# One decoder step: y's put-back products in halves of float32r, and w1 and w3 loaded in another row order

**Profiler page.** One profiled execution on the slowest core, in us unless ns is written; L12 is line 12 of the kernel. 1 busy time (PEld: TensorE's weight loads), 2 busy tenths in 40 slices (PEclk: granted clock), 3 DMA queues, 4 the chain that ended last, 5 costly groups with the idle time before them and its releaser, 6 DMA issues.

```text
span 912.7 us, 16502 instructions
## 1 busy us (share of the span) xinstructions
PE 854.4 (94%) x5331; PEld 649.3 (71%) x5331; DVE 550.4 (60%) x1052; ACT 459.3 (50%) x785; POOL 166.5 (18%) x214
## 2 busy tenths in 40 slices
PE   6579999999999999999979999999999999999996
PEld 3468988898898888899869997774444344443474
DVE  2676778778787877878786552374333252343465
ACT  2466687777768677877893331174111111111163
POOL 0033335242443525153310000002000000000000
PEclk9969899999989999999979999989999999999998
DMA  8137273835628283554719513985999999999801
GB/s 222 47 78 189 74 213 87 215 93 134 189 69 231 79 216 95 157 153 107 222 56 284 174 47 93 332 306 205 396 391 397 392 395 394 393 396 392 301 1 52
DMA packets 208602, 188.53 MB, mean 207 GB/s; under 512 B 8000, under 2 KB 166392, under 8 KB 208568
## 3 DMA queue, kind: packets, MB, share of 16 engines
q1 hardware_dynamic: 206116, 186.53, 63.9%
q10 hardware_dynamic: 2452, 1.57, 0.7%
HBM read 176.88 MB, written 11.21 MB: 206 GB/s over the span
## 4 chain that ended last, share of the span: by engine, by line
PE 73%; DVE 9%; ACT 8%; issue 6%; DMA 1%; DVEq 1%; ACTq 0%; SPq 0%
PE bank L1844 13%; PE bank L1877 6%; PE bank L1525 6%; PE bank L1526 5%; PE bank L1529 5%; PE bank L1801 5%; PE bank L1897 3%; PE bank L1731 3%; PE bank L1795 3%; PE bank L1707 3%; PE bank L1600 3%; PE bank L1696 2%; PE bank L1702 2%; PE bank L1594 2%; ACT cv L759 1%
## 5 line engine op out<-in xcount | busy, mean ns | idle before, releaser
L1525 PE MATMUL bank<-h_hi,whi 128*128 128x288 f32 x640 | 187.3, 316 | 3.7 <-DVE h_lo L1046 2.1
L1526 PE MATMUL bank<-h_lo,whi 128*128 128x288 f32 x640 | 181.6, 306 | 0.0
L1417 DVE TENSOR_TENSOR xT<-xT,bank 128x288 f32<-128x288 f32 x128 | 51.0, 450 | 140.3 <-PE bank L1801 140.1
L1525 PEld LDWEIGHTS bank<-h_hi,whi 128*128 128x128 f32 x640 | 127.0, 199 | 10.8 <-issue 6.8
L1526 PEld LDWEIGHTS bank<-h_lo,whi 128*128 128x128 f32 x640 | 127.0, 198 | 0.9
L1053 DVE TENSOR_TENSOR wlo<-wb,whi 128x1024 fp32r<-128x1024 f32 x82 | 107.1, 1308 | 27.4 <-ACT whi L728 20.0
L728 ACT ACTIVATE whi<-wb 128x1024 fp32r<-128x1024 f32 x82 | 86.9, 1061 | 28.4 <-PE bank L1529 15.1
L1529 PE MATMUL bank<-h_hi,wlo 128*128 128x288 f32 x640 | 98.8, 297 | 0.0
L1529 PEld LDWEIGHTS bank<-h_hi,wlo 128*128 128x128 f32 x640 | 90.8, 191 | 0.1
L978 ACT ACTIVATE Gs<-bank 128x512 f32<-128x512 f32 x16 | 9.6, 597 | 131.4 <-PE bank L1844 131.4
L1877 PE MATMUL bank<-wb,a_T 128*64 128x512 f32 x256 | 58.5, 598 | 0.0
(11 more groups left out here) (392 smaller groups left out, 1616.4 us busy)
## 6 DMA issues: line engine op xcount, KB each, us to landing
wb<-in_w SPq DMA_DIRECT2D x80, 1024.0 KB, 13.8
wb<-in_w_in SPq DMA_DIRECT2D x80, 512.0 KB, 4.1
wb3a<-in_w SPq DMA_DIRECT2D x16, 1024.0 KB, 13.7
arena<-in_state_ssd SPq DMA_DIRECT2D x16, 512.0 KB, 6.1
out_new_ssd_s<-arena SPq DMA_DIRECT2D x16, 512.0 KB, 6.0
wb<-in_w_br_ssd SPq DMA_DIRECT2D x16, 512.0 KB, 6.0
wb<-in_w_br_lru SPq DMA_DIRECT2D x8, 512.0 KB, 5.6
wb<-in_w_out SPq DMA_DIRECT2D x8, 512.0 KB, 4.3
```

Source lines behind the costliest of these rows:

```text
L1417: v.tensor_tensor(xT[:, p + 4 * h, :], xT[:, p + 4 * h, :], BACK[2 * (p % 2) + h][:, 0:T], ALU.add).then_inc(cmb_done.sem, 1)
L1525: mm(bP[i % 2][:, 0:T], hi, h_hi[:, k, :], start=(k == 0), stop=False)
L1526: mm(bP[i % 2][:, 0:T], hi, h_lo[:, k, :], start=False, stop=False)
```

**Old kernel.**

| | us |
|---|---|
| median of 3 runs | 911.96 (908.06 to 912.42) |
| the profiled execution, its own time | 914.82 |
| its span in the profile | 912.7 |
| PE busy in the span | 854.4 (94%) |
| DVE busy | 550.4 (60%) |
| ACT busy | 459.3 (50%) |
| all put-back products (L1801, x272), sum of durations | 46.2 |

**Computes.**

```python
def hier_moe(h, w_rg, b_rg, w_re, b_re, w1, w3, w2):
    bsz, L, D = h.shape
    t = h.reshape(bsz * L, D)
    ...            # a group of 4, then the two best of its 4 experts: weights w, experts e_id
    combine = jnp.sum(jax.nn.one_hot(e_id, N_EXPERTS, dtype=jnp.float32) * w[..., None], axis=1).astype(h.dtype)
    out = jnp.zeros_like(t)
    for e in range(N_EXPERTS):          # 16 experts, w1 and w3 1024 x 512, w2 512 x 1024
        act = jax.nn.silu(t @ w1[e]) * (t @ w3[e])
        out = out + (combine[:, e:e + 1] * act) @ w2[e]
    return out.reshape(bsz, L, D)
```

**Patch.** Three things change. First, `back` holds only zeros and ones and is float32r; the combine weight of each slot (`w_slot`, one column) is formed by a product and a reduction on VectorE and multiplied in when y leaves PSUM. Second, y leaves PSUM as two float32r tensors, `y_hi` (rounded, by ScalarE) and `y_lo` (what is left, by VectorE), and a put-back is a sum of single-pass products of both: 16 products per step in place of 8 of float32. Third, w1 and w3 are laid out with row p*8+k on partition p, so that a transfer takes 8 KB in one piece from each partition's part of HBM in place of four pieces of 2 KB; the tokens' rows get the same order by the transposes, which write PSUM with a step of 8 elements. On VectorE the third `combine` of a step moves behind the making of `back`.

```diff
--- before.py
+++ after.py
@@ -198,6 +198,9 @@
         rb = sb("rb", [1, 20])
         u = sb("u", [P, T])
         rr = sb("rr", [P, T])
+        over_ii = ExitStack()
+        y_lo = over_ii.enter_context(nc.sbuf_tensor("y_lo", [P, 512], F32R))
+        over_ii.close()
         ii = sb("ii", [P, T])
         TT = sb("TT", [P, T])
         aS = sb("aS", [P, T])
@@ -243,10 +246,14 @@
         hlastR = sbe("hlastR", [TB, D], F32R)
         pick = sbe("pick", [TB, 3, SB], F32R)
         eA = sbe("eA", [TB, 3, SB])
-        back = [sbe(f"back{i}", [P, T]) for i in range(2)]
+        over_back = ExitStack()
+        back_f = over_back.enter_context(nc.sbuf_tensor("back_f", [P, T], F32))
+        over_back.close()
+        back = [sbe(f"back{i}", [P, T], F32R) for i in range(2)]
         a_T = sbe("a_T", [P, FC, S])
         sg_T = sbe("sg_T", [P, FC, S])
-        y_sb = sbe("y_sb", [P, 512])
+        y_hi = sbe("y_hi", [P, 512], F32R)
+        w_slot = sbe("w_slot", [P, 1])
         Gs = sbe("Gs", [P, 512])
         AB = sbe("AB", [P, 2, 3])
         ABs = sbe("ABs", [P, 2, 3])
@@ -329,6 +336,7 @@
         ABrow = ybf[:, 0:576].rearrange("p (i t) -> p i t", i=2)
         WABrow = ybf[:, 576:1152].rearrange("p (i t) -> p i t", i=2)
         backt = ybf[:, 1152:1440]
+        slot_w = ybf[:, 1152:1728]
         yrow = yb[:, :, :].rearrange("p a b -> p (a b)")[:, 0:3072].rearrange("p (c n) -> p c n", c=3)
         eT = gb
         mg = hT
@@ -420,7 +428,7 @@
                         + ["acc7", "rsF", "M", "dsub", "pick0"] + [f"ae{j}" for j in range(8)] + ["wAB", "steps", "rows"])
         e_norm = sem("e_norm")
         tok_f32, tok_lo = sem("tok_f32"), sem("tok_lo")
-        accf = back[0][:]
+        accf = back_f[:]
         acce = Gs[:, 0:T]
 
         w_land = [sem(f"w_land{m}") for m in range(RING)]
@@ -429,6 +437,7 @@
         gathered, x_ready = sig("gathered", LS, BT), sig("x_ready", LS)
         ga_out = sig("ga_out", LS)
         gt_ready, silu_e, act_ready = sig("gt_ready", LS), sig("silu_e", LS), sig("act_ready", LS)
+        y_low_ready = sig("y_low_ready", LS, 1)
         y_ready, back_ready = sig("y_ready", LS, 1), sig("back_ready", LS, 1)
         cmb_ready, cmb_done = sig("cmb_ready", 4 * LS), sig("cmb_done", 8 * LS, 4)
         gate_done = sem("gate_done")
@@ -446,12 +455,12 @@
                         + ["x4_7", "xg7", "acc7", "yrs", "out1", "out3", "out5"])
         xg = ya
         gt = [gl[:], Gs[:, 0:T]]
-        accy = back[0][:]
+        accy = back_f[:]
         rsy = wAB[:, 0, :]
 
         w_in = a["w_in"][0].rearrange("(k p) c -> p k c", p=P)
-        w1 = a["w1"].rearrange("l e (k p) f -> (l e) p k f", p=P)
-        w3 = a["w3"].rearrange("l e (k p) f -> (l e) p k f", p=P)
+        w1 = a["w1"].rearrange("l e (p k) f -> (l e) p k f", p=P)
+        w3 = a["w3"].rearrange("l e (p k) f -> (l e) p k f", p=P)
         w2 = a["w2"].rearrange("l e (k p) n -> (l e) p k n", p=P)
         w_lru = a["w_br_lru"][0].rearrange("(k p) c -> p k c", p=P)
         w_ssd = a["w_br_ssd"][0].rearrange("(k p) c -> p k c", p=P)
@@ -691,8 +700,10 @@
 
             pool.wait_ge(br_small.sem, br_small.at(0, 6))
             pool.wait_ge(b_done.sem, b_done.at(3, 6))
-            eng.memset(y_sb[:], 0.0).then_inc(y_ready.sem, 1)
-            eng.memset(back[1][:], 0.0).then_inc(back_ready.sem, 1)
+            pool.wait_ge(br_done.sem, br_done.at(3, 2))
+            eng.tensor_scalar(y_hi[:], cst[:, 0:512], 0.0, None, ALU.mult).then_inc(y_ready.sem, 1)
+            eng.tensor_scalar(y_lo[:], cst[:, 0:512], 0.0, None, ALU.mult).then_inc(y_low_ready.sem, 1)
+            eng.tensor_scalar(back[1][:], cst[:, 0:T], 0.0, None, ALU.mult).then_inc(back_ready.sem, 1)
             pool.wait_ge(act_mid.sem, act_mid.at("ers"))
             for k in range(KC):
                 eng.tensor_tensor(eT[:, k, :], eT[:, k, :], rs2, ALU.mult).then_inc(e_norm, 1)
@@ -942,9 +953,13 @@
             def hi(i):
                 c, hf = i // 2, i % 2
                 act.wait_ge(pe_mid.sem, pe_mid.at(f"ht{i}"))
-                cols = slice(512 * hf, 512 * hf + 512)
-                act_f(htok_lo(c, False)[:, cols], R4[i % 4][0:TB, :], ACT.Identity, scale=rsF[0:TB, c:c + 1]).then_inc(tok_f32, 1)
-                ch.step(act_f(htok[:, c, cols], R4[i % 4][0:TB, :], ACT.Identity, scale=rsF[0:TB, c:c + 1]), act_mid, f"hi{i}")
+                src = R4[i % 4][0:TB, :].rearrange("t (k p) -> t k p", k=KC)
+
+                def by_block(h):
+                    return h.rearrange("t (k p) -> t k p", k=KC)[:, :, 64 * hf:64 * hf + 64]
+
+                act_f(by_block(htok_lo(c, False)), src, ACT.Identity, scale=rsF[0:TB, c:c + 1]).then_inc(tok_f32, 1)
+                ch.step(act_f(by_block(htok[:, c, :]), src, ACT.Identity, scale=rsF[0:TB, c:c + 1]), act_mid, f"hi{i}")
 
             act.wait_ge(d_out, 16 * 6)
             for i in range(6):
@@ -980,7 +995,8 @@
                     act_f(sg_T[:], bGT[:, :].rearrange("p (f h s) -> p f h s", f=FC, h=2)[:, :, 0, :], ACT.Silu).then_inc(silu_e.sem, 1)
                     x_out(j % BT, gathered.at(q, j + 1), bX, xq[(j // BT + 1) % 2])
                     act.wait_ge(w_free.sem, w_free.at(q, 4 * j + 4))
-                    act_f(y_sb[:], bE[:, :], ACT.Copy).then_inc(y_ready.sem, 1)
+                    act.wait_ge(back_ready.sem, back_ready.at(q, j + 1))
+                    act_f(y_hi[:], bE[:, :], ACT.Identity, scale=w_slot[:, 0:1]).then_inc(y_ready.sem, 1)
 
             ch = Chain(act, act_ch2)
             for j in X3:
@@ -1379,8 +1395,8 @@
             match_slots(lambda ins: ch.step(ins, dve_mid, "pick0"))
             for i in range(6):
                 c, cols = i // 2, slice(512 * (i % 2), 512 * (i % 2) + 512)
-                dve.wait_ge(tok_f32, i + 1)
-                dve.wait_ge(act_mid.sem, act_mid.at(f"hi{i}"))
+                dve.wait_ge(tok_f32, 2 * c + 2)
+                dve.wait_ge(act_mid.sem, act_mid.at(f"hi{2 * c + 1}"))
                 v.tensor_tensor(htok_lo(c, True)[:, cols], htok_lo(c, False)[:, cols], htok[:, c, cols].bitcast(F32), ALU.subtract).then_inc(tok_lo, 1)
             for j in range(8):
                 dve.wait_ge(act_mid.sem, act_mid.at(f"e{j}"))
@@ -1409,7 +1425,7 @@
             match_slots(lambda ins: ch.tell(ins, picked, 1))
             dve.wait_ge(act_mid.sem, act_mid.at("wrow"))
             with dve.Fori(0, n_loops) as q:
-                ch.enter(q, 3 * LS + 6 * 2)
+                ch.enter(q, 4 * LS + 6 * 2)
                 for j in range(LS):
                     def combine(p):
                         dve.wait_ge(cmb_ready.sem, cmb_ready.at(q, 4 * j + p + 1))
@@ -1417,14 +1433,16 @@
                             v.tensor_tensor(xT[:, p + 4 * h, :], xT[:, p + 4 * h, :], BACK[2 * (p % 2) + h][:, 0:T],
                                             ALU.add).then_inc(cmb_done.sem, 1)
 
-                    for p in range(3):
-                        combine(p)
-                    ch(v.scalar_tensor_tensor(out=backt, in0=ABrow[:, 0, :], scalar=rowid[:, 0:1], in1=WABrow[:, 0, :],
-                                              op0=ALU.is_equal, op1=ALU.mult))
-                    ch(v.scalar_tensor_tensor(out=back[j % 2][:], in0=ABrow[:, 1, :], scalar=rowid[:, 0:1], in1=WABrow[:, 1, :],
-                                              op0=ALU.is_equal, op1=ALU.mult))
-                    ch.tell(v.tensor_tensor(back[j % 2][:], back[j % 2][:], backt, ALU.add), back_ready, j + 1)
+                    combine(0)
+                    combine(1)
+                    ch(v.scalar_tensor_tensor(out=slot_w, in0=ABrow.rearrange("p i t -> p (i t)"), scalar=rowid[:, 0:1],
+                                              in1=WABrow.rearrange("p i t -> p (i t)"), op0=ALU.is_equal, op1=ALU.mult))
+                    ch(v.tensor_reduce(w_slot[:, 0:1], slot_w, AX.X, ALU.add))
+                    ch(v.tensor_scalar(backt, ABrow[:, 0, :], rowid[:, 0:1], None, ALU.is_equal))
+                    ch.tell(v.scalar_tensor_tensor(out=back[j % 2][:], in0=ABrow[:, 1, :], scalar=rowid[:, 0:1], in1=backt,
+                                                   op0=ALU.is_equal, op1=ALU.add), back_ready, j + 1)
                     ch(v.tensor_scalar(rowid[:], rowid[:], float(S), None, ALU.add))
+                    combine(2)
                     dve.wait_ge(silu_e.sem, silu_e.at(q, j + 1))
                     v.tensor_tensor(a_T[:], sg_T[:], bGT[:, :].rearrange("p (f h s) -> p f h s", f=FC, h=2)[:, :, 1, :],
                                     ALU.mult).then_inc(act_ready.sem, 1)
@@ -1432,6 +1450,9 @@
                     if j % BT == BT - 1:
                         dve.wait_ge(gathered.sem, gathered.at(q, j + 1))
                         match_slots(lambda ins: ch.tell(ins, picked, j // BT + 2))
+                    dve.wait_ge(y_ready.sem, y_ready.at(q, j + 1))
+                    v.scalar_tensor_tensor(out=y_lo[:], in0=bE[:, :], scalar=w_slot[:, 0:1], in1=y_hi[:].bitcast(F32),
```

(13 more changed lines are left out.)

**Effect.** The edit saved 1.3% of the run time.

| | before | after |
|---|---|---|
| median, us | 910.01 (906.71 to 912.42, 4 runs) | 897.63 (894.7 to 900.5, 4 runs) |
| profiled execution, its own time | 914.82 | 900.5 |
| its span | 912.7 | 898.7 |

The ratio of after to before is 0.987, with a 95% interval of 0.983 to 0.990: faster by 12.4 us in the medians. The span of the profiled execution fell by 14.0 us.

A forecast was written before the change was run, and what follows sets the result against it. It took TensorE to bound the expert loop, with transfers close behind. Savings of 14.7 us over 16 steps and about 0.9 after the loop, less 1 us and 1 us allowed for losses, gave 898.5 us, range 893 to 907.

The forecast's parts named there:

- Its mechanism: In the expert loop, bound by TensorE: put-backs as single-pass products of high and low parts save 0.92 us per step.
- small terms outside the loop: Outside the loop: about 0.9 us saved after it, 1 us lost on token transposes and copies, 1 us on late a_T and Gs.
- rival of 355 GB/s: Expert loop's transfers: 8 KB pieces move worse, at 355 GB/s, setting 17.7 us per step, about 921 us; slower given 0.06.
- the gain after the loop: Last put-backs, after the expert loop: the cheaper products were to save about 0.9 us there.
- the first step: First of the loop's 16 steps: counted like the others at 0.92 us saved, within 14.7 us in all.
- The allowance of 2.0 us: Losses allowed for: 1 us for token transposes and their copies, which happen once, and 1 us for a_T and Gs coming late.

**Why the prediction was right.**

The prediction was 898.5 us and the time 897.63. Its mechanism held in the loop; its small terms outside the loop did not, and that they cancelled was partly luck.

**The main cause.** The loop of experts is bound by TensorE, and the put-backs (the products that add an expert's output y to the tokens' columns) are on its path. In the chain of waits they took 2.55 us per step before and 1.65 us after, 0.90 less where 0.92 had been forecast, and the step went from 15.35 to 14.45 us. Over the fifteen steps between the first and the last y that is 13.6 us of the 14.0 us by which the profiled span fell. For one pair of blocks of y, the two float32 products (64 rows each) cost 0.48 us, which is four times 0.12; with y in a high and a low part, four single-pass products cost 0.27, from 0.73 for two pairs and 0.46 for one. The prediction had 0.25. That leaves 0.19 us for the switch in each group, against 0.21 before, so the four pairs gave 0.84 us and the three switches 0.06. The products of the two halves of 64 rows still run side by side: four products one after the other, at 0.12 us each, would have made 0.48 and left no gain. The Trainium skill states in "TensorEngine Tiling (Array Packing)", under Key Properties, that different tiles can execute in parallel; the trace agrees with these 0.27 us.

**The layout gives nothing by itself and is needed all the same.** The prediction said that 8 KB pieces would move at 410 to 415 GB/s and that at the old rate 3 to 5 us would be lost. The transfers moved at a mean of 417, slices of almost only 8 KB pieces at 425, so its rival of 355 GB/s fell. (The 921 us given for that rival are not added up there. The kernel with the new put-backs alone puts them nearer 928, by an estimate: its loop of 222.3 us at 394 GB/s would be 246.7 at 355, 30.0 more than 216.7.) With the new layout alone the loop kept its 230.3 us and the kernel took 907.66 us against 909.59 (ratio 0.996 to 1.0005). With the new put-backs alone the loop took 222.3 us and the kernel 901.88 us; in its last steps TensorE waited for weights up to 0.9 us at a time, and these steps were 15.97 us apart, which is what 6.29 MB need at 394 GB/s. With both the loop took 216.7 us. So 5.6 us of the 13.6 hang on the faster transfers in the profiled loops, slightly over the forecast; the medians put the two kernels 4.7 us apart (901.88 and 897.16). Even after the change the transfers (6.29 MB at 417 GB/s, 15.1 us) are slower than TensorE's step of 14.45; what was loaded ahead covers the difference, and no wait for a weight is left. The Trainium skill's page "DMA: Bandwidth & Descriptors" (Why small descriptors are slow) tells of a fixed cost per packet in the transfer engine; the trace agrees in direction, with 387 GB/s where pieces of 2 KB prevail, 405 where those of 4 KB do, and 425 where those of 8 KB do. The Trainium skill's section Where 436 GB/s comes from, on the same page, gives a ceiling of 435 for the ports, and says that the memory side binds at about 358, one core's half of what a memory stack gives to two. The 417 measured here, with one core at work, is above that half, and the measurement decides.

**The step that failed: the gain after the loop.** The prediction counted 0.9 us saved in the last put-backs. The time from the last ACTIVATE of y to the end grew instead, from 47.1 to 48.8 us. Inside the loop the making of y_lo, y's low part, is hidden behind twelve products of 2.58 us; after the last step nothing stands in front of it. TensorE was idle for 1.85 us where it had been idle for 0.85, and its granted clock then went from 1.00 (2.4 GHz) to 0.50 (1.2 GHz). In the first profile of the changed kernel this fell on the put-backs (2.17 us, where the loop's pieces would make 1.3) and on the first 32 products of the gate that follows (8.67 us, against 7.99); in a second one mainly on the gate products (9.29 us). The second one lets the two costs be told apart: the gate's first product starts 3.59 us after the last product for y (850.15 - 846.56), where it was 3.06 (868.61 - 865.55), which is 0.5 us for the wait; the gate's 32 products take 1.3 us longer, most of it the clock, as they took 8.22 us in the kernel described below, where the clock stayed up. The chain of waits after the last y, before:

```profile
865.57 0.61 ACT y_sb L983
866.18 0.22 issue
866.40 2.21 PE bank L1801 x16
868.61 7.99 PE bank L1897 x32
```

and in the first profile of the changed kernel, with a microsecond of its windows (the granted clock stands behind the engines' counts):

```profile
849.94 0.70 ACT y_hi L999
850.64 1.14 issue
851.77 2.17 PE bank L1824 x16
853.94 8.67 PE bank L1922 x32
```

```profile
852.00:853.00 1.00, 1.00 (x10) 1.00 (x10) 0.46 (x1) 0.00 (x0) 0.00 (x0) 0.50 0.00 0
```

With the products of y_hi, the high part, put ahead of the wait for y_lo the granted clock stayed at 1.00 (2.4 GHz), and the time from the last ACTIVATE of y to the end was 47.7 us: of the 1.7 or 1.8 us lost in the two profiles, 1.1 or 1.2 came back. The Trainium skill describes in "TensorE: Matmul & The Clock Gate" (What's actually happening) a gate that passes half or all of the clock's pulses by how busy the array has been; the trace agrees in the two levels, 1.00 and 0.50. The 0.9 us were not there at full clock either: in that kernel the put-backs are done early, but the first gate product waits for VectorE's add (0.47 us) and ScalarE's copy (0.54 us) and starts 3.23 us after the last product for y (851.26 - 848.03), no sooner than the 3.06 before.

**A second term that was missed: the first step.** The prediction counted sixteen steps at 0.92 us; one of them gained about 0.2. From the start of the products that spread the slot numbers (in the chain at 617.07 before, 615.23 after) to the first y it is 18.2 us before and 18.0 after. In the first step VectorE comes late from matching the slots, and the operations that make the 0/1 matrix and the slots' weights take it from 624.12 to 628.05 us, 3.9 us where the old ones took 1.7. TensorE then waits 0.47 us for the activation a_T; the timeline shows it:

```profile
628.91 0.42 DVE L1447 TENSOR_TENSOR a_T<-sg_T,bank 128x256 f32<-128x256 f32 x1
...
629.38 1.94 PE L1901 MATMUL bank<-wb,a_T 128*64 128x512 f32 x8 [0.47 <-DVE a_T L1447]
```

That this VectorE work is the reason was read from the trace and not tried by itself.

**The sum.** The loop 13.6, the first step 0.2, less 1.7 after the loop, makes 12.1 us; the medians differ by 12.4, and the interval of the ratio allows about 9 to 15. The forecast was 14.7 + 0.9 - 2.0 = 13.6 us off a median of 911.96. The allowance of 2.0 us, meant for the tokens' transposes and for the activation and the copy before it coming late, covered costs that for the most part arose elsewhere; and the median before, with a fourth run, is 910.01 us. So a gain forecast 1.2 us too large and a start 1.95 us too high ended 0.9 us from the measured time, which is partly luck. The transposes cost nothing that shows: the 24 of them had a mean duration of 277 ns before and after. (They write neighbouring columns 64 elements apart in PSUM, where the description of the change says 8: the copy reads eight groups of 64 there.) The profiled pair shows 14.0 us because in it two groups of products ahead of the loop, unchanged, also took less: 1.73 instead of 2.23 us, and the routing products 9.51 instead of 10.68. In the profile before, the granted clock was 0.50 from about 599 to 605.8 us, in the one after from about 599.3 to 602.8. This was not the change's doing, as a second profile of the changed kernel has 2.61 and 10.28 us for the same two groups.

**What to carry to other kernels.**

Where a small float32 product stands on TensorE's path and one factor is exact in one pass (zeros and ones), splitting the other factor into a high and a low half can halve its time (here 0.48 to 0.27 us for a pair of blocks); move any real weight out of the exact factor to where the other one leaves PSUM. Work out the rate that the shorter step asks of the transfers at the same time: a layout that gains nothing while TensorE sets the step can carry about 40% of the gain once the step is shorter (here 5.6 of 13.6 us). Look at the last iteration by itself, since an extra operation that is hidden in the loop stands open after it, and TensorE's idle time can cost once more through the clock.

**What was not expected of the hardware.**

An idle stretch of TensorE of 1.85 us after the loop was followed by a granted clock of 0.50 for about 3.4 us in all three profiles where it stood, two of the changed kernel and one of the kernel with the new put-backs alone (first 32 gate products 8.67, 9.29 and 9.24 us). With idle stretches of 0.85 us (the kernel before and the one with the new layout alone), or of 0.94 and 0.69 us apart from each other (the products of y_hi first), the clock stayed at 1.00 (7.99, 7.98 and 8.22 us). The transfers moved 417 GB/s with most pieces of 8 KB, against 394 with pieces of 2 and 4 KB, for the same bytes on one core.
